# The last turn of a pipelined state-space mixer: the last input map's part, the outputs and the last block's kernels in another order

## The edit

In the turn i = 6, TensorE makes `kernels(7)` behind both parts of `input_map(7)` and `outputs_near(4)`, not ahead of them; ScalarE copies in the matching order: all three parts of map 7, the outputs of block 4, then the kernels of block 7.

```diff
@@ ScalarE @@
             for i in range(NB + LAG):
-                if i == NB - 2:
-                    kern_copy(NB - 1)
                 if i + 1 < NB:
                     map_copy(i + 1, (0, 1))
                 if i < NB - 2:
                     kern_copy(i)
-                if LAG <= i != NB - 1:
+                if LAG <= i < NB - 2 or i >= NB:
                     y_copy(i - LAG)
                 if i == NB - 3:
                     kern_copy(NB - 2)
                 if i + 1 < NB:
                     map_copy(i + 1, (2,))
+                if i == NB - 2:
+                    y_copy(i - LAG)
+                    kern_copy(NB - 1)
@@ TensorE @@
             for i in range(NB - 1):
                 additions(i)
-                if i == NB - 2:
-                    kernels(NB - 1)
                 input_map(i + 1, (0, 1))
                 if i < NB - 2:
                     kernels(i)
                 ...
                 input_map(i + 1, (2,))
+                if i == NB - 2:
+                    kernels(NB - 1)
```

## The program it belongs to

```python
def s5_mixer(u, lambda_re, lambda_im, log_step, b_re, b_im, c_re, c_im, d_skip, w_glu):
    ...
    bu = jnp.einsum('blgh,gph->blgp', ug, b_bar)
    a = jnp.broadcast_to(lam_bar, (1, seq_len, S5_GROUPS, S5_STATE))
    _, states = lax.associative_scan(_ssm_combine, (a, bu), axis=1)
    y = jnp.einsum('blgp,ghp->blgh', states, c).real.reshape(bsz, seq_len, D_MODEL)
    y = y + d_skip.astype(f32) * u32
    g = jax.nn.gelu(y).astype(u.dtype)
    val, gate = jnp.split(g @ w_glu, 2, axis=-1)
    return val * jax.nn.sigmoid(gate)
```

## The kernel as it stood

| | |
|---|---|
| median of 3 runs | 442.98 us |
| profiled execution, its own time | 442.92 us |
| span of its slowest core (core 4) | 441.1 us |
| spans of the eight cores | 436.6 to 441.1 us |
| granted clock of the cores | 0.989 to 0.992 |
| busy: TensorE, VectorE, ScalarE, GpSimd | 92%, 72%, 59%, 6% |
| end of the mixer's outputs, core 4 (last L1019 matmul) | 97.7 us |
| first matmul of the GLU (L1065), core 4 | 99.1 us |

### One profiled run, no edit

One profiled execution on the slowest core, in us unless ns is written; L12 is line 12 of the kernel. 1 busy time (PEld: TensorE's weight loads), 2 busy tenths in 40 slices (PEclk: granted clock), 3 DMA queues, 4 the chain that ended last, 5 costly groups with the idle time before them and its releaser, 6 DMA issues.

```text
span 441.1 us, 10603 instructions; the slowest of 8 cores (436.6 to 441.1 us)
## 1 busy us (share of the span) xinstructions
PE 406.3 (92%) x4199; PEld 321.8 (73%) x4199; DVE 317.6 (72%) x723; ACT 259.7 (59%) x563; POOL 28.4 (6%) x31
## 2 busy tenths in 40 slices
PE   0775799799999999999999999999999999999995
PEld 0554678579999999999999999999475444444531
DVE  6999998868888999999999977767166204434411
ACT  1894698269777687878778766656055304323420
POOL 2002246100000000000000000000013000000000
PEclk9999899999999999999999999999999999999998
DMA  8923345938987379889797889757988999999300
GB/s 202 332 95 60 58 78 89 147 59 259 343 297 198 97 205 308 248 288 274 251 338 212 289 275 290 220 194 254 315 295 244 329 337 344 340 343 345 130 0 25
DMA packets 30685, 99.33 MB, mean 225 GB/s; under 512 B 3563, under 2 KB 13101, under 8 KB 25261
## 3 DMA queue, kind: packets, MB, share of 16 engines
q1 hardware_dynamic: 27965, 95.55, 70.1%
q10 hardware_dynamic: 2672, 3.11, 2.6%
HBM read 97.40 MB, written 1.25 MB: 224 GB/s over the span
## 4 chain that ended last, share of the span: by engine, by line
PE 82%; DVE 12%; ACT 3%; issue 2%; DMA 1%; ACTq 0%; DVEq 0%
PE ps L1065 31%; PE ps L1066 15%; PE ps L1159 12%; PE ps L1167 6%; PE ps L1375 4%; PE ps L973 2%; PE ps L1010 2%; PE ps L960 2%; DVE win_t L1551 1%; PE ps L1174 1%; DVE prob L1801 1%; ACT u L733 1%; ACT win L647 1%; PE ps L1019 1%; PE ps L987 1%
## 5 line engine op out<-in xcount | busy, mean ns | idle before, releaser
L1629 DVE TENSOR_TENSOR w_lo<-raw,w_hi 128x1024 fp32r<-128x1024 f32 (+1 forms) x88 | 104.7, 1194 | 20.0 <-ACT w_hi L696 20.0
L696 ACT ACTIVATE w_hi<-raw 128x1024 fp32r<-128x1024 f32 (+1 forms) x88 | 90.5, 1033 | 25.6 <-PE ps L1066 24.9
L1065 PE MATMUL ps<-xu,w_hi 128*128 128x424 f32 x336 | 102.9, 371 | 0.2 <-issue 0.2
L1066 PE MATMUL ps<-xu,w_lo 128*128 128x212 f32 x336 | 87.4, 260 | 0.0
L1065 PEld LDWEIGHTS ps<-xu,w_hi 128*128 128x128 f32 x336 | 63.3, 189 | 2.3 <-ACT w_hi L696 0.4
L1066 PEld LDWEIGHTS ps<-xu,w_lo 128*128 128x128 f32 x336 | 64.2, 191 | 0.0
L1065 PE MATMUL ps<-act,w_hi 128*128 128x420 f32 x176 | 53.2, 368 | 0.0
L1066 PE MATMUL ps<-act,w_lo 128*128 128x210 f32 x176 | 45.5, 259 | 0.0
L1065 PE MATMUL ps<-xg,w_hi 128*128 128x420 f32 x128 | 39.1, 370 | 0.0
L1066 PEld LDWEIGHTS ps<-act,w_lo 128*128 128x128 f32 x176 | 33.6, 191 | 0.0
L1065 PEld LDWEIGHTS ps<-act,w_hi 128*128 128x128 f32 x176 | 33.0, 188 | 0.5
(11 more groups left out here) (337 smaller groups left out, 736.4 us busy)
## 6 DMA issues: line engine op xcount, KB each, us to landing
raw<-w_up SPq DMA_DIRECT2D x44, 512.0 KB, 5.7
raw<-w_glu SPq DMA_DIRECT2D x16, 512.0 KB, 10.6
raw<-w_dn SPq DMA_DIRECT2D x16, 448.0 KB, 5.8
big_act<-w_up SPq DMA_DIRECT2D x7, 1024.0 KB, 13.0
big<-w_up SPq DMA_DIRECT2D x6, 1024.0 KB, 18.1
big_raw<-w_up SPq DMA_DIRECT2D x5, 1024.0 KB, 17.0
big<-w_dn SPq DMA_DIRECT2D x5, 1024.0 KB, 16.9
big<-w_q SPq DMA_DIRECT2D x4, 1024.0 KB, 9.5
```

The costliest lines, as they stand in the source:

```text
L696: run(w_hi[:, s % NSPL, 0:n], raw_of(s), ACT.Copy).then_inc(hi_done, 1)
L1065: mm(acc_of(a, 2 * n), hi, x[:, k, :, :].rearrange("p e n -> p (e n)"), start=start, stop=False)
L1066: return mm(acc_of(a, n), lo, x[:, k, 0, 0:n], start=False, stop=stop)
L1629: tt(w_lo[:, s % NSPL, n], raw_of(s)[:, n], f32(w_hi[:, s % NSPL, n]), ALU.subtract).then_inc(lo_done, 1)
```

## Timing with the edit

Slower: a run takes 0.66% more time than it did.

The changed kernel is slower. The ratio of its time to that of the kernel before is 1.0066, 95% interval 1.0047 to 1.0086, which on 442.94 us (median of 12 runs) is 2.9 us: about 445.9 us. The four executions that are counted took 444.74, 446.11, 446.23 and 446.57 us. Eight of its 12 executions were disturbed (463.8 to 467.2 us, with cores at a lower granted clock) and are left out, which is why the median over all 12, 464.47 us, is not used.

The account below looks back on a forecast made before the run. Short chains over TensorE, ScalarE and DMA were taken to set the pace between 83 and 98 us. A delay of 1.7 less 0.2 gave +1.5 us: 442.98 + 1.5 = 444.5 us, range 443.2 to 445.6.

Parts of the forecast that it names:

- kernels(7) fills TensorE's wait and additions(7) begins sooner: TensorE before additions(7): kernels(7), about 0.9 us, fills a 0.69 us wait behind a 0.98 us gap; additions(7) starts 1.4 us earlier.
- this is worth nothing: At the mixer's end: the earlier additions bring nothing, because the new chain through ScalarE ends last.
- a write takes 3.8 us to land: Write of block 7's kernels to DRAM: issued at about 87.5 us, lands 3.8 us later, at about 91.2.
- The strongest case for the other side: Write lands in little over 2 us, block 5's copy is in time, outputs_far(7) some 0.5 us sooner: about 442.5 us.
- The times of the new chain: ScalarE after the landing: issues 2.49, table load 1.28, GELUs 1.79, block 5 copy 0.48 us; copy ends at about 97.0.
- the clock was put at nothing: TensorE behind the new wait: the sum of 1.7 - 0.2 us holds no term for a lower clock.
- the term for the delay of `outputs_far(7)`, 1.7 us: TensorE at the mixer's end: outputs_far(7) waits for block 5's copy, beginning at about 97.0 us instead of 95.31.
- The 0.2 us that was to come back behind `outputs_far(7)`: outputs_far(7) took somewhat longer than usual before, 1.81 us, so perhaps 0.2 us of the delay comes back.
- nothing behind the mixer gives the loss back: Behind the mixer TensorE runs nearly without gaps, so the loss at the mixer's end, 1.5 us, reaches the kernel's end.

## Looking back

### Why the prediction was wrong: the mechanism was right, its cost too small

Predicted were 444.5 us, 1.5 us more than before, with 445.6 as the upper bound. Measured were 2.9 us more, about 445.9 us. The direction and the chain held; the size did not.

The main cause: the change issues the write of block 7's kernels 2.7 us later (4.04 us after additions(6) in place of 1.37, mean of the cores), and ScalarE, which works in order, stands until this write has landed before it can issue its Toeplitz reads, run the GELUs and copy block 5's outputs, for which TensorE's `outputs_far(7)` waits. With ScalarE's four reads freed of that wait the ratio was 1.0001 (0.9988 to 1.0014); with only ScalarE's list changed and TensorE's order left as before it was 1.0076 (1.0060 to 1.0092). The second is as large as the whole loss. A part of the loss comes on top of the late chain: where TensorE now waits longest, its clock falls to the lower level behind the wait.

- That kernels(7) fills TensorE's wait and additions(7) begins sooner: right. Counted from the end of additions(6), it began after 3.58 us in place of 4.44. That this is worth nothing, since the chain through ScalarE ends last: right too.
- That a write takes 3.8 us to land: right here. The median was 3.7 us with the change, and the gap from write to first read 3.1 to 4.5 us over the cores. The strongest case for the other side, a write that lands in little over 2 us, did not come about; with only ScalarE's list changed the gap was 1.8 to 2.6 us on three cores and 3.3 to 4.2 on five, so the landing time is not fixed. The Trainium skill ("DMA: Bandwidth & Descriptors", section "Anatomy of one DMA — SWDGE (gpsimd) path") says of DMAs that GpSimd issues that most of the fixed cost is the wait until the last byte is confirmed in the target memory, and puts the fixed part at about 2.0 us, with 436 GB/s behind it. This write is issued by ScalarE, on another path; carried over to its 120 KB, those figures would give an estimate of 2.3 us. The trace shows 3.7, and the measurement decides.
- The times of the new chain: close. The prediction put the start of `outputs_far(7)` at 97.0 us on core 4, which is 13.6 us after the end of additions(6). Measured were 13.74 us as mean of the cores, 14.23 on core 4 itself.
- **A step that failed: the clock was put at nothing.** The sum took all work behind the new wait at full clock. The wait ahead of `outputs_far(7)` is now 1.1 to 3.0 us, and on two of the eight cores of the profiled execution the granted clock fell to 0.50 behind it; there `outputs_far(7)` took 2.24 and 2.12 us in place of 1.36, and the way from its start to the GLU 4.66 and 4.54 us in place of 3.35. In the four counted executions cores with a mean clock of 0.989 or more spanned 440.9 us on average, those from 0.984 to 0.988 442.5 us, those below 443.4 us, and 23 of 32 cores were under 0.989 (28 of 112 in the kernel before). When 1.3 us of idle matmuls filled the wait, it was 8 of 32, and the time was 444.83 us. The Trainium skill ("TensorE: Matmul & The Clock Gate", "Part 1: The HAM clock gate") states that the gate is set by how busy TensorE has been recently and that being throttled is the default. By that rule a new wait can cost more than its length; the trace agrees on two of its eight cores, where 1.2 and 1.3 us came on top, and shows no such cost on the other six.
- **The other step that failed: the term for the delay of `outputs_far(7)`, 1.7 us.** It measured 2.3 us, on the mean of the cores (11.48 us after additions(6) before, 13.74 after) and on core 4 alike (11.94 and 14.23). The prediction set its new start against core 4 of one execution. Against the mean, the new start was right and the old one 0.5 us too late; core 4 had a gap of 0.98 us ("issue") inside `outputs_near(4)`, where the others had 0 to 0.71 us. On core 4 itself, the old start was right and the new one 0.6 us too early. Which of the two is to blame, one execution of each kernel cannot tell.
- The 0.2 us that was to come back behind `outputs_far(7)`: near by luck. From there to the GLU 3.81 us became 3.66. But that is 0.46 us given back at full clock, as the gaps inside `outputs_far(7)` went away, less 0.31 us lost to the clock.
- That nothing behind the mixer gives the loss back: right, 342.0 us from the first GLU matmul to the end before, 342.2 after.

The sum as the runs show it: the chain's delay of 2.26 us less 0.46 is 1.8 us, for which the prediction had 1.5. A core on which the clock fell lost 1.2 to 1.3 us up to the GLU (1.3 to 1.8 us with only ScalarE's list changed). If that befell 23 of 32 cores, it makes an estimate of 0.9 to 1.3 us on the mean, and the two add up to 2.7 to 3.1 us. Measured were 2.95 us in mean spans of a core (439.45 to 442.40), of which filling the wait took back 0.93. The size of the clock's share stays uncertain: this last difference rests on four executions of each kernel, whose ratio intervals (1.0047 to 1.0086 and 1.0028 to 1.0065) overlap.

Not shown: why TensorE has "issue" gaps, always at the same few places in its list, that differ so much from core to core (0 to 1.8 us). With all eight Toeplitz reads of block 7 freed of the write the ratio was 1.0026, more than with four, and longer gaps of this kind in `outputs_far(5)` are the only candidate seen there. The change moves these gaps, too: `outputs_near(4)` took 1.20 us on the mean before and 0.64 after, `outputs_far(5)` 1.62 before and 2.60 after. That costs the changed kernel nothing, as TensorE waits for ScalarE behind them.

### What to carry to other kernels

When work is moved behind other work on one engine, follow its product into every in-order queue that waits for it. Here 1 us of matmuls was placed well for TensorE, but its product opens a write and read-back through DRAM, and ScalarE stands in its own list at the landing, with three later jobs behind it. Start such a round trip as early as possible, or put its wait where nothing urgent stands behind it. Take the cost of a new chain against the same points on several cores, since a single core of one execution can be half a microsecond off, and allow for the clock where a wait of TensorE grows by some microseconds.

### What the runs showed of the hardware

- A wait of 2.29 us in TensorE was followed by a granted clock of 0.50 on core 4. A wait of 2.29 us on core 2, one of 2.52 on core 1 and one of 2.75 on core 6 of the same execution were not: `outputs_far(7)` took 1.36 us there. Of the waits ahead of `outputs_far(7)` in the traces of the changed kernel and of the one with only ScalarE's list changed, all seven of 3.0 us or more were followed by the drop, one of the four from 2.2 to 2.8, and none of the five under 1.3. So equal waits can end either way, and that spreads the times.
- Extra matmuls need not cost time, and here they probably saved some: with ten transposes whose results nothing reads the kernel took 444.83 us, where the changed kernel's four counted executions had a median of 446.17; the two ratio intervals overlap.
- The low clock can last far beyond the wait. Core 1 with only ScalarE's list changed, whose wait of 3.01 us ended at 96.78 us, by stretches:

```profile
98.00:100.00 2.00, 1.60 (x35) 0.73 (x20) 1.30 (x2) 0.36 (x3) 0.00 (x0) 0.50 0.00 0
100.00:102.00 2.00, 1.83 (x9) 1.83 (x10) 0.91 (x1) 1.74 (x3) 0.00 (x0) 0.50 0.13 20
102.00:104.00 2.00, 2.00 (x9) 1.93 (x9) 0.74 (x3) 1.97 (x6) 0.00 (x0) 0.50 0.89 283
```

There TensorE is already busy with the GLU, and the clock is still at its lower level up to 104 us; from 104 to 106 us it is 0.98.
